# Query projections of a streaming encoder layer: whole fp32 weights and 132 fp32 tokens in place of split halves

## The chip, the cores and the metric

The kernel runs as one program on all 8 cores of one Trainium2 chip; cores 0 to 3 lie on one die, cores 4 to 7 on the other. Nothing is exchanged between cores: each works on its own 132 output tokens and up to 892 tokens before them that those may attend to. The metric is the device time in microseconds of the slowest core. A core has a matrix engine (PE, or TensorE; its weight loads are shown apart as PEld), a vector engine (DVE), a scalar engine (ACT), a general engine (POOL) and a queue that issues DMAs (SP). Each runs its own instruction list in order, and they wait for each other on semaphores.

## The reference, cut to what matters

One encoder layer: a feed-forward block, a token mixer with two kinds of attention heads, and a second feed-forward block. The change lies in the mixer's input projection, whose query columns are these:

```python
h = x + 0.5 * rms_norm(swiglu(rms_norm(x, ff1_pre_g), ...), ff1_post_g)
hn = rms_norm(h, mix_pre_g)                 # normalised, times the gain
p = hn @ w_in                               # 1024 x (3*512 + 3*512)
sb_q, sb_k, sb_v, d_q, d_k, d_v = split(p)  # stick-breaking heads, differential heads
z = einsum(sb_q, sb_k) * 64 ** -0.5         # scores
w = exp(log_sigmoid(z) + (reversed cumsum of log_sigmoid(-z)))
o = einsum(w, sb_v)                         # and a softmax difference for d_q, d_k, d_v
```

All of it is fp32.

## The kernel before, in words

A core holds 1024 token slots; the last 132 (slots Q0 = 892 to 1023, MQ = 132) are its own. Keys and values are projected for all 1024 slots, queries only for the 132. A projection unit is 128 output columns; there are 8 units, of which the first 4 are stick-breaking (two heads each) and the last 4 differential.

**Two ways to multiply in fp32.** Through most of the kernel, an fp32 operand is split into a high part rounded to the type fp32r and the remainder, its low part, so that a product is three fp32r matmuls (high x high, high x low, low x high). In the trace these have the type f32 too. The splitting of a weight piece (1024 x 128, one `raw` slot) takes ACT (`split_hi`, L1362: the high part `wh`) and then POOL (`split_lo`, L2462: `wl`, which overwrites `raw` in place). The small matmuls at the end of the kernel (second feed-forward block, L1223, L1245) multiply whole fp32 operands of 132 columns; the trace records each such matmul as two instructions.

**The query projection before** (`project`, L1053, its last branch): for each of 8 slices of the contraction one matmul with `wh` and one with `wl`, each against 264 columns, the 132 tokens' high and low parts side by side. So 16 matmuls of 264 columns, whose PSUM bank holds two halves. DVE (`query_evac`, L2103) copies one half to `qsum` (L2110), adds the other (L2112) and scales the sum into `qf` (L2120). ACT makes the query's high part (`q_high`, L1599: `qbh` or `qdh`), DVE its low part (`query_low`, L2122: `qbl` or `qdl`), and PE's scores (L875 to L877 with `qbh,kh`) need both.

**What sets the order.** Each engine's list is written out by hand. Projections fill PE between the stages of the attention (`UPFRONT`, `FILL`, `FILL_DIFF`). Weight pieces are loaded in the order of `MIX` into four slots (0 for K, 1 for Q, 2 and 3 for V), and split in that order at places given by `SPLIT_TICK` and by a few explicit calls.

**The start of the mixer**, where the change touches most engines: ACT splits the first query weight and copies the 132 tokens' residual rows to `hq` (L1583). POOL makes the first query weight's low part, waits for the last sum of squares (PE, L1027), and clears four query tiles (L2474, semaphore `zeroed`). DVE waits for that before it evacuates the first key projection (`kf`, L2101), splits a value weight (L1878), adds cached keys (L565), makes the first values (L2139, L2151) and the first query. PE meanwhile goes on with the second half of K, eight transposes (L1267), the first query projection, a value tile, the first scores, two value tiles, the next scores and then the first suffix sums (L1097, which need `spl`, L2268, on DVE). The values in this list need the second V piece, whose low part POOL makes (L2465).

Of the kernel before, what the change touches and what calls it, by code (L numbers as in the profile page):

```python
# [27 lines left out]
P = 128  # L28
# [10 lines left out]
MQ = 132  # L39
# [110 lines left out]
for _p in MIX:  # L150
    _landed[SLOT[_p]] += 16
    LOADS[_p] = _landed[SLOT[_p]]
ORDER = {p: n for n, p in enumerate(MIX)}
DVE_MIX = [("V", 0, 0), ("V", 0, 1), ("K", 0), ("V", 1, 0)]
MIX_COUNT = {p: 1 + [q for q in MIX if (q in DVE_MIX) == (p in DVE_MIX)].index(p) for p in MIX}

SPLIT_TICK = {2: [("Q", 2)], 3: [("K", 2)], 6: [("Q", 3)], 7: [("K", 3)], 9: [("V", 2, 0), ("V", 2, 1)], 10: [("Q", 4)],
              11: [("K", 4)], 14: [("Q", 5)], 15: [("K", 5)], 16: [("V", 3, 0), ("V", 3, 1)]}

# [133 lines left out]
for _k in range(KC):  # L293
    ACT_BRIDGE += [("high", 0, _k)] + [("square", 1, _k + 3)] * (_k + 3 < KC)
    if _k == 5:
        ACT_BRIDGE += [("split", 0, ("K", 0))]
ACT_BRIDGE += [("root", 1, 0)] + [("high", 1, k) for k in range(KC)] + [("split", 1, ("Q", 0))]


def build_program(nc):  # L300
# [25 lines left out]
    with ctx:  # L326
# [91 lines left out]
        kh, kl = at("kh", [P, SLOTS], F32R), at("kl", [P, SLOTS], F32R)  # L418
        qsum, qf = at("qsum", [P, MQ], F32), at("qf", [P, MQ], F32)

# [18 lines left out]
        diff_end = where[0]  # L439
        where[0] = max(diff_end, sb_end)  # L440
        assert where[0] <= 224 * 1024, where[0]

# [18 lines left out]
        def sem(name):  # L461
            return ctx.enter_context(nc.semaphore(name))
# [26 lines left out]

        v0_full, v0_lo, p_full, q_raw, q_hi, q_lo, k_added, k_hi, k_lo, k_lo_v, v0_added, v_hi, v_lo, tail_hi, tail_lo = (  # L490
            sem(n) for n in ("v0_full", "v0_lo", "p_full", "q_raw", "q_hi", "q_lo", "k_added", "k_hi", "k_lo", "k_lo_v", "v0_added",
                             "v_hi", "v_lo", "tail_hi", "tail_lo"))
        p_free = [sem("p_free0"), sem("p_free1")]

        q_half, hg_ready = (sem(n) for n in ("q_half", "hg_ready"))

# [34 lines left out]
        def free_sem(item):  # L531
            return p_free[INDEX[item] % 2]
# [58 lines left out]
        def gain_of(g):  # L591
            return gains[:, KC * g:KC * g + KC]
# [287 lines left out]
        def _(pe):  # L880
# [172 lines left out]
            def project(item, part=0, parts=1):  # L1053
                kind, bank = item[0], proj_bank(item)
                if part == 0:
                    if INDEX[item] >= 2:
                        pe.wait_ge(free_sem(item), INDEX[item] // 2)
                    for piece in [("V", item[1], j) for j in range(2)] if kind == "V" else [(kind, item[1])]:
                        pe.wait_ge(mix_ready_v if piece in DVE_MIX else mix_ready, MIX_COUNT[piece])
                todo = [(k, n) for k in range(KC) for n in ((0, 2) if kind == "Q" else range(3))]  # L1060
                for k, n in todo[part * len(todo) // parts:(part + 1) * len(todo) // parts]:
                    wa, xa = ((wh, xh), (wh, xl), (wl, xh))[n]
                    if kind == "V":
                        out, lhsT, rhs = bank[:, 0:PAIR], xa[:, k, item[2] * P:(item[2] + 1) * P], wa[:, 2:4, k, :]
                    elif kind == "K":
                        out, lhsT, rhs = bank, wa[:, SLOT["K", item[1]], k, :], xa[:, k, half(item[2])]
                    else:
                        out, lhsT, rhs = bank[:, 0:MQ2], wa[:, SLOT["Q", item[1]], k, :], x[:, :, k, Q0:SLOTS]
                    last = pe.matmul(out, lhsT, rhs, start=(k, n) == todo[0], stop=(k, n) == todo[-1])  # L1069
                if part == parts - 1:  # L1070
                    last.then_inc(p_full, 1)
# [287 lines left out]
        def _(act):  # L1359
# [239 lines left out]
            def q_high(unit):  # L1599
                act.wait_ge(q_raw, unit + 1)  # L1600
                if unit > SB_UNITS + 1:
                    act.wait_ge(ds_full, 3 * (unit - SB_UNITS - 1))
                elif 2 <= unit < SB_UNITS:
                    act.wait_ge(z_full, PER_UNIT * (unit - 1))
                if unit < SB_UNITS:
                    for h in range(2):
                        r = slice(HD * h, HD * h + HD)
                        last = act.activation(qbh[r, unit % 2, h, :], qf[r, :], ACT.Copy)
                else:
                    last = act.activation(qdh[:, unit % 2, :], qf[:], ACT.Copy)  # L1610
                last.then_inc(q_hi, 1)
# [8 lines left out]
            def tail_high(unit):  # L1620

                act.wait_ge(q_raw, unit + 1)
                act.activation(qth[0:HD, 0:TAIL], qf[0:HD, P:MQ], ACT.Copy)
                act.activation(qth[HD:P, TAIL:2 * TAIL], qf[HD:P, P:MQ], ACT.Copy).then_inc(tail_hi, 1)
# [29 lines left out]
            evac_high(finished(0, 0), True)  # L1654
            for p in MIX[6:8]:
                split_hi(p)
            for tick in range(TICKS):
# [84 lines left out]
            for e in range(3):  # L1742
# [17 lines left out]
                evacuate(FILL_DIFF[e][3])  # L1760
                if e == 0:
                    split_hi(("Q", 6))
                if e == 1:
                    split_hi(("Q", 7))

# [52 lines left out]
        def _(dve):  # L1818
# [284 lines left out]
            def query_evac(unit):  # L2103

                item = ("Q", unit)
                dve.wait_ge(p_full, INDEX[item] + 1)
                bank = proj_bank(item)
                if unit:
                    dve.wait_ge(q_raw, unit)
                dve.tensor_copy(qsum[:], bank[:, MQ:MQ2]).then_inc(q_half, 1)  # L2110
                dve.wait_ge(q_half, unit + 1)
                dve.tensor_tensor(qsum[:], bank[:, 0:MQ], qsum[:], ALU.add).then_inc(free_sem(item), 1)  # L2112
                dve.wait_ge(free_sem(item), INDEX[item] // 2 + 1)
                if unit:
                    dve.wait_ge(q_lo, unit)
                if unit > SB_UNITS:
                    dve.wait_ge(tail_lo, unit - SB_UNITS)

                scale = HD ** -0.5 / (1.0 if unit < SB_UNITS else SLOPES[unit - SB_UNITS])
                dve.scalar_tensor_tensor(qf[:], qsum[:], scale, rstd[:, Q0:SLOTS], ALU.mult, ALU.mult).then_inc(q_raw, 1)  # L2120

# [292 lines left out]
        def _(pool):  # L2414
# [52 lines left out]

            split_lo(("Q", 0))
            pool.wait_ge(x_ready, NT * KC)
            pool.wait_ge(sums, summed_n(1, KC - 1))  # L2470
            pool.wait_ge(xh_ready, NT * KC)
            pool.wait_ge(hq_ready, 1)
            for q in (qbh, qbl, qth, qtl):
                pool.memset(q[:].bitcast(F32), 0.0).then_inc(zeroed, 1)  # L2474
# [7 lines left out]
            k_low(0, 1)  # L2482
            for p in MIX[6:8]:
                split_lo(p)

# [16 lines left out]
            for e in range(3):  # L2502
# [10 lines left out]
                k_low(SB_UNITS + e + 1, 1)  # L2513
                if e == 0:
                    split_lo(("Q", 6))
                if e == 1:
                    split_lo(("Q", 7))
                if e == 1:
# [150 lines left out]
```

## Time and profile before

| | |
|---|---|
| median of 3 runs | 1167.68 us (1167.43 to 1319.33) |
| profiled execution, its own time | 1168.45 us |
| span of its slowest core (core 1) | 1166.3 us |
| spans of the 8 cores | 1157.1 to 1166.3 us |
| PE busy on that core | 1119.0 us, 96% of the span |
| DVE, ACT, POOL busy | 57%, 36%, 22% |

The profile is of the slowest core of one execution; the trace holds all 8. Times inside it count from the span's start. The mixer's part that the change touches runs from about 739 to 990 us. "Granted clock" is the share of TensorE's full speed (2.4 GHz) that the chip granted; 0.50 is the lower of its two levels, 1.2 GHz. An idle time in brackets stands before the instruction, with the engine and line that ended it. PE matmuls are pipelined, so the duration of one is longer than the distance to the next; distances between starts are what a matmul costs in a stream.

### The profile page before, as it was taken

What the parts mean: (1) busy time and instruction counts of PE and PEld (TensorE: products, weight loads), DVE (VectorE), ACT (ScalarE), POOL (GpSimd) and SP (SyncE); (2) the same over time, 40 slices, a digit from 0 to 9 for tenths busy, and PEclk for the clock granted to TensorE, in tenths of its full rate; (3) what the DMA queues carried; (4) which work ended last, traced back from release to release, by engine and by line L of the source; (5) the groups of instructions that cost most, each with busy time, mean ns of one, the idle gap of its engine ahead of it and who ended that gap; (6) DMA issues with size and microseconds to landing.
All of it is one profiled execution on the core that took longest, in us unless ns stands there. A gap on an engine that the chain in (4) does not pass through costs nothing. (4 is left out here: it accounts for less than half of the span.)

```text
span 1166.3 us, 15593 instructions; the slowest of 8 cores (1157.1 to 1166.3 us)
## 1 busy us (share of the span) xinstructions
PE 1119.0 (96%) x6130; PEld 965.4 (83%) x6130; DVE 660.6 (57%) x970; ACT 423.3 (36%) x752; POOL 261.8 (22%) x182
## 2 busy tenths in 40 slices
PE   6889999999999999999999999989999999989996
PEld 5668888888888888888888876778999889889996
DVE  6766666666666666666666489666646444232202
ACT  7843333333333333333333255544545323220001
POOL 0132233332223333333333000222242322000001
PEclk9989999999999999999999999989999999999998
DMA  9411111111111111111111241311211310999940
GB/s 271 129 55 55 55 55 55 55 55 47 53 55 55 55 55 52 47 47 52 48 48 53 85 151 68 115 53 44 89 55 26 106 44 15 307 302 310 289 127 19
DMA packets 48392, 106.53 MB, mean 91 GB/s; under 512 B 5696, under 2 KB 18496, under 8 KB 48192
## 3 DMA queue, kind: packets, MB, share of 16 engines
q1 hardware_dynamic: 48320, 105.54, 29.2%
q8 instruction: 49, 0.80, 0.3%
q14 instruction: 23, 0.19, 0.1%
HBM read 103.39 MB, written 2.13 MB: 90 GB/s over the span
## 5 line engine op out<-in xcount | busy, mean ns | idle before, releaser
L875 PE MATMUL ps<-operands_a,op_hi 128*128 128x512 f32 x352 | 138.2, 392 | 10.5 <-DVE b L1861 10.5
L1832 DVE TENSOR_TENSOR op_lo<-op_sum,op_hi 128x512 fp32r<-128x512 f32 x118 | 90.8, 782 | 97.5 <-POOL op_sum L2435 96.3
L876 PE MATMUL ps<-operands_a,op_hi 128*128 128x512 f32 x352 | 137.6, 391 | 0.0
L877 PE MATMUL ps<-operands_a,op_lo 128*128 128x512 f32 x352 | 137.4, 390 | 0.0
L875 PE MATMUL ps<-hidden_r,wdh 128*128 128x512 f32 x320 | 125.6, 392 | 3.2 <-DVE wdl L1867 3.2
L2441 POOL TENSOR_TENSOR hidden<-hidden,rstd 128x512 f32<-128x512 f32 x44 | 70.2, 1596 | 258.8 <-ACT hidden L1469 258.8
L876 PE MATMUL ps<-hidden_r,wdh 128*128 128x512 f32 x320 | 125.5, 392 | 0.0
L877 PE MATMUL ps<-hidden_r,wdl 128*128 128x512 f32 x320 | 125.5, 392 | 0.0
L1979 DVE TENSOR_TENSOR y<-ps,y 128x1024 f32<-128x1024 f32 x72 | 87.8, 1219 | 53.9 <-PE ps L877 53.9
L1424 ACT ACTIVATE hidden<-ps 128x512 f32<-128x512 f32 x80 | 47.9, 599 | 183.0 <-PE ps L877 181.5
L1069 PE MATMUL ps<-x,wh 128*128 128x512 f32 (+1 forms) x320 | 97.8, 379 | 0.2 <-POOL wl L2465 0.2
L875 PE MATMUL ps<-operands_b,op_hi 128*128 128x512 f32 x240 | 93.5, 390 | 2.2 <-DVE op_lo L1832 2.2
L877 PE MATMUL ps<-operands_b,op_lo 128*128 128x512 f32 x240 | 93.4, 389 | 0.0
L876 PE MATMUL ps<-operands_b,op_hi 128*128 128x512 f32 x240 | 93.4, 389 | 0.0
L875 PEld LDWEIGHTS ps<-operands_a,op_hi 128*128 128x128 f32 x352 | 66.6, 189 | 24.3 <-DVE b L1861 10.5
L1223 PE MATMUL ps<-ym,w 128*128 128x132 f32 x704 | 81.2, 279 | 2.3 <-DVE ym L2374 2.3
L1223 PEld LDWEIGHTS ps<-ym,w 128*128 128x128 f32 x704 | 80.9, 193 | 2.5 <-issue 2.5
L877 PEld LDWEIGHTS ps<-operands_a,op_lo 128*128 128x128 f32 x352 | 66.5, 189 | 13.9
L876 PEld LDWEIGHTS ps<-operands_a,op_hi 128*128 128x128 f32 x352 | 66.6, 189 | 13.8
L1413 ACT ACTIVATE op_hi<-op_sum 128x512 fp32r<-128x512 f32 x118 | 73.5, 623 | 8.0 <-POOL op_sum L2435 7.7
L875 PEld LDWEIGHTS ps<-hidden_r,wdh 128*128 128x128 f32 x320 | 60.6, 189 | 16.2 <-issue 3.6
L2465 POOL TENSOR_TENSOR wl<-raw,wh 128x1024 fp32r<-128x1024 f32 x20 | 48.3, 2422 | 110.6 <-ACT wh L1364 110.6
(278 smaller groups left out, 2254.5 us busy)
## 6 DMA issues: line engine op xcount, KB each, us to landing
w<-wg SPq DMA_DIRECT2D x22, 512.0 KB, 8.1
w<-wu SPq DMA_DIRECT2D x22, 512.0 KB, 8.2
w<-wd SPq DMA_DIRECT2D x22, 512.0 KB, 6.1
wd_raw<-wd SPq DMA_DIRECT2D x80, 128.0 KB, 2.3
a_raw<-wg SPq DMA_DIRECT2D x22, 256.0 KB, 3.2
a_raw<-wu SPq DMA_DIRECT2D x22, 256.0 KB, 3.8
op_sum<-wg SPq DMA_DIRECT2D x20, 256.0 KB, 3.3
op_sum<-wu SPq DMA_DIRECT2D x20, 256.0 KB, 2.5
```

The source lines that it names most:

```text
L875: pe.matmul(out, wa, xa, start=start, stop=False, skip_group_check=True)
L876: pe.matmul(out, wa, xb, start=False, stop=False, skip_group_check=True)
L877: return pe.matmul(out, wb, xa, start=False, stop=stop, skip_group_check=True)
L1069: last = pe.matmul(out, lhsT, rhs, start=(k, n) == todo[0], stop=(k, n) == todo[-1])
L1223: last = pe.matmul(ps[:, gate_bank(c) + j, 0:MQ], w2[:, slot, k, :], ym[:, k, :], start=k == 0, stop=k == KC - 1)
L1413: act.activation(op_hi[:, op_slot(op), :, :], op_fp32(c, op), ACT.Copy).then_inc(op_hi_ready, 1)
L1424: act.activation(h_part(c, part), ps[:, PRODUCT[op][0], :], ACT.Copy).then_inc(copied, 1)
L1832: dve.tensor_tensor(op_lo[:, op_slot(op), :, :], op_fp32(c, op), op_hi[:, op_slot(op), :, :].bitcast(F32), ALU.subtract).then_inc(op_ready, 1)
L1979: dve.tensor_tensor(tiles2(y[:, d, :]), bank, tiles2(y[:, d, :]), ALU.add).then_inc(y_done, 1)
L2441: pool.tensor_tensor(g, g, rstd[:, tile(t)], ALU.mult).then_inc(scaled_silu, 1)
L2465: pool.tensor_tensor(wl[:, slot, :, :], raw[:, slot, :, :], wh[:, slot, :, :].bitcast(F32), ALU.subtract).then_inc(mix_ready, 1)
```

## The change: whole fp32 operands for the queries

The 132 tokens' normalised input is made once in fp32, `xq` = `hq` times the gain, by one POOL instruction. The query projection is then 8 matmuls of 132 columns, of the whole weight `raw` and `xq`. The query weights are split no more: 8 instructions of ACT and 8 of POOL go, and the table of split places loses its queries. The evacuation is one DVE instruction, which reads PSUM and scales. PE waits for `xq` and for the weight's DMA in place of the split.

```diff
-SPLIT_TICK = {2: [("Q", 2)], 3: [("K", 2)], 6: [("Q", 3)], 7: [("K", 3)], 9: [("V", 2, 0), ("V", 2, 1)], 10: [("Q", 4)],
-              11: [("K", 4)], 14: [("Q", 5)], 15: [("K", 5)], 16: [("V", 3, 0), ("V", 3, 1)]}
+SPLIT_TICK = {3: [("K", 2)], 7: [("K", 3)], 9: [("V", 2, 0), ("V", 2, 1)], 11: [("K", 4)], 15: [("K", 5)],
+              16: [("V", 3, 0), ("V", 3, 1)]}
...
-ACT_BRIDGE += [("root", 1, 0)] + [("high", 1, k) for k in range(KC)] + [("split", 1, ("Q", 0))]
+ACT_BRIDGE += [("root", 1, 0)] + [("high", 1, k) for k in range(KC)]
...
+        xq = at("xq", [P, KC, MQ], F32)
...
-                    for piece in [("V", item[1], j) for j in range(2)] if kind == "V" else [(kind, item[1])]:
+                    if kind == "Q":
+                        pe.wait_ge(xq_ready, 1)
+                        pe.wait_ge(raw_in[SLOT[item]], LOADS[item])
+                    for piece in {"V": [("V", item[1], j) for j in range(2)], "K": [("K", item[1])], "Q": []}[kind]:
...
-                todo = [(k, n) for k in range(KC) for n in ((0, 2) if kind == "Q" else range(3))]
+                todo = [(k, n) for k in range(KC) for n in range(1 if kind == "Q" else 3)]
...
-                        out, lhsT, rhs = bank[:, 0:MQ2], wa[:, SLOT["Q", item[1]], k, :], x[:, :, k, Q0:SLOTS]
+                        out, lhsT, rhs = bank[:, 0:MQ], raw[:, SLOT[item], k, :], xq[:, k, :]
...
-                dve.tensor_copy(qsum[:], bank[:, MQ:MQ2]).then_inc(q_half, 1)
-                dve.wait_ge(q_half, unit + 1)
-                dve.tensor_tensor(qsum[:], bank[:, 0:MQ], qsum[:], ALU.add).then_inc(free_sem(item), 1)
-                dve.wait_ge(free_sem(item), INDEX[item] // 2 + 1)
...
-                dve.scalar_tensor_tensor(qf[:], qsum[:], scale, rstd[:, Q0:SLOTS], ALU.mult, ALU.mult).then_inc(q_raw, 1)
+                dve.scalar_tensor_tensor(qf[:], bank[:, 0:MQ], scale, rstd[:, Q0:SLOTS], ALU.mult, ALU.mult).then_inc(free_sem(item), 1)
...
-            split_lo(("Q", 0))
             pool.wait_ge(x_ready, NT * KC)
             pool.wait_ge(sums, summed_n(1, KC - 1))
             pool.wait_ge(xh_ready, NT * KC)
             pool.wait_ge(hq_ready, 1)
+            times_gain(pool, xq, hq, gain_of(G_MIX_PRE), slice(0, KC)).then_inc(xq_ready, 1)
             for q in (qbh, qbl, qth, qtl):
                 pool.memset(q[:].bitcast(F32), 0.0).then_inc(zeroed, 1)
...
-            for p in MIX[6:8]:
-                split_lo(p)
+            split_lo(("K", 1))
```

The other edits are of the same kind: the splits of the second, seventh and eighth query weight go on both engines, the waits of ACT for the evacuated query name another semaphore, and the counts of split pieces leave the queries out.

**POOL at the start of the mixer**, from the four clears on; `wl<-raw,wh` is a weight's low part, `kl` a key's. Before, with the first query weight, then the second V piece, then the second K and Q:

```order
L2465 TENSOR_TENSOR wl<-raw,wh 128x1024
L2474 MEMSET qbh 128x528
L2474 MEMSET qbl 128x528
L2474 MEMSET qth 128x128
L2474 MEMSET qtl 128x128
L2478 TENSOR_TENSOR kl<-kf,kh 128x512
L2465 TENSOR_TENSOR wl<-raw,wh 128x1024
L2478 TENSOR_TENSOR kl<-kf,kh 128x512
L2465 TENSOR_TENSOR wl<-raw,wh 128x1024 x2
```

And now:

```order
L599 TENSOR_TENSOR xq<-hq,gains_sb 128x1056
L2468 MEMSET qbh 128x528
L2468 MEMSET qbl 128x528
L2468 MEMSET qth 128x128
L2468 MEMSET qtl 128x128
L2472 TENSOR_TENSOR kl<-kf,kh 128x512
L2459 TENSOR_TENSOR wl<-raw,wh 128x1024
L2472 TENSOR_TENSOR kl<-kf,kh 128x512
L2459 TENSOR_TENSOR wl<-raw,wh 128x1024
```

The first query weight's split stood ahead of POOL's wait for the last sum of squares; `xq` stands behind that wait and ahead of the four clears. Of the two splits at the end of the piece one is left, the second K.

**DVE, the first query**, between the first values (`values_102`, the high and low parts of V) and the query's low part. Before:

```order
L565 TENSOR_TENSOR kf<-kf,kadd 128x256
L2195 COPY row_rstd<-ps 128x8
L2198 TENSOR_TENSOR row_rstd<-row_rstd,keep 128x1
L2139 SCALAR_TENSOR_TENSOR vadd<-ps,row_rstd,vadd 128x256 x2
L2151 SCALAR_TENSOR_TENSOR values_102<-ps,row_rstd,values_102 128x256 x2
L2110 COPY qsum<-ps 128x132
L2112 TENSOR_TENSOR qsum<-ps,qsum 128x132
L2120 SCALAR_TENSOR_TENSOR qf<-qsum,rstd 128x132
L2151 SCALAR_TENSOR_TENSOR values_102<-ps,row_rstd,values_102 128x256 x2
L2127 TENSOR_TENSOR qbl<-qf,qbh 64x132 x2
```

And now:

```order
L567 TENSOR_TENSOR kf<-kf,kadd 128x256
L2189 COPY row_rstd<-ps 128x8
L2192 TENSOR_TENSOR row_rstd<-row_rstd,keep 128x1
L2133 SCALAR_TENSOR_TENSOR vadd<-ps,row_rstd,vadd 128x256 x2
L2145 SCALAR_TENSOR_TENSOR values_102<-ps,row_rstd,values_102 128x256 x2
L2114 SCALAR_TENSOR_TENSOR qf<-ps,rstd 128x132
L2145 SCALAR_TENSOR_TENSOR values_102<-ps,row_rstd,values_102 128x256 x2
L2121 TENSOR_TENSOR qbl<-qf,qbh 64x132 x2
```

Three instructions have become one; the others keep their order.

## Rows read from the trace of the kernel before

**Rows 1.** The page, part 1: busy us, share of the span, instructions of each engine.
```profile
PE 1119.0 (96%) x6130; PEld 965.4 (83%) x6130; DVE 660.6 (57%) x970; ACT 423.3 (36%) x752; POOL 261.8 (22%) x182
```

**Rows 2.** Spans of the two slowest cores, with the mean granted clock.
```profile
core 0: 1166.1 us, clock 0.988
core 1: 1166.3 us, clock 0.987
```

**Rows 3.** PE's waits on core 1, 740 to 775 us: total, times, longest.
```profile
PE ps L875 <- DVE qbl L2127: 1.6, 1, 1.6
```

**Rows 4.** PE's waits on core 0, 740 to 775 us.
```profile
PE ps L1069 <- POOL wl L2465: 1.6, 1, 1.6
...
PE ps L1069 <- DVE values L2151: 1.1, 1, 1.1
```

**Rows 5.** Core 1 by stretch: PE, PEld, DVE, ACT, POOL busy, then granted clock, DMA, GB/s.
```profile
768.00:773.00 5.00, 5.00 (x15) 4.09 (x15) 3.69 (x7) 3.00 (x5) 0.00 (x0) 0.50 0.02 3
```

**Rows 6.** The same stretch of core 0.
```profile
768.00:773.00 5.00, 3.69 (x21) 3.04 (x20) 3.48 (x8) 2.73 (x6) 0.00 (x0) 1.00 0.31 108
```

**Rows 7.** PE in order of time, core 1: start, duration, line, operands, idle time before.
```profile
767.30 0.59 PE L1097 MATMUL ps<-sph,tri 128*128 128x264 f32 x1 [3.18 <-DVE spl L2268]
...
773.55 0.29 PE L1097 MATMUL ps<-sph,tri 128*128 128x264 f32 x1
```

**Rows 8.** PE in order of time, core 0: first scores, first suffix sums, first carry.
```profile
759.74 0.29 PE L875 MATMUL ps<-qbh,kh 128*128 128x264 f32 x1
...
769.76 0.39 PE L1097 MATMUL ps<-sph,tri 128*128 128x264 f32 x1 [1.31 <-DVE spl L2268]
...
773.36 0.28 PE L1097 MATMUL ps<-sph,tri 128*128 128x264 f32 x1
```

**Rows 9.** PE, core 1: the second query projection's first matmul, and what follows it.
```profile
777.05 0.28 PE L1069 MATMUL ps<-x,wh 128*128 128x264 f32 x1
...
778.99 0.28 PE L875 MATMUL ps<-wth,values 128*128 128x264 f32 x1
```

**Rows 10.** Line L1223 alone (fp32, 132 columns): PE busy with records, PEld, clock, DMA.
```profile
1040.00:1100.00 60.00, 60.00 (x536) 60.00 (x535) 1.00 0.99 305
```

**Rows 11.** DVE, the query evacuation: ns shortest/median/longest, first and last start.
```profile
L2110 DVE COPY qsum<-ps x8: 284/293/296, 754.1 to 981.5; 128x132 f32<-128x132 f32 x8
L2112 DVE TENSOR_TENSOR qsum<-ps,qsum x8: 295/296/296, 754.4 to 981.8; 128x132 f32<-128x132 f32 x8
L2120 DVE SCALAR_TENSOR_TENSOR qf<-qsum,rstd x8: 295/297/565, 754.7 to 982.2; 128x132 f32<-128x132 f32 x8
```

**Rows 12.** POOL in order of time, core 1.
```profile
743.84 0.54 POOL L2474 MEMSET qbh<- 128x528 f32 x1 [1.19 <-PE ps L1027]
...
759.32 4.95 POOL L2465 TENSOR_TENSOR wl<-raw,wh 128x1024 fp32r<-128x1024 f32 x2 [4.20 <-ACT wh L1364]
...
966.27 1.95 POOL L2521 TENSOR_TENSOR hg<-hq,gains_sb 128x1056 f32<-128x1056 f32 x1
```

**Rows 13.** DVE in order of time, core 1.
```profile
745.24 0.69 DVE L2101 TENSOR_TENSOR kf<-ps,rstd 128x512 f32<-128x512 f32 x1 [5.73 <-POOL qtl L2474]
...
759.65 5.56 DVE L2148 TENSOR_TENSOR values<-vadd,values 128x256 fp32r<-128x256 f32 x4
```

**Rows 14.** ACT in order of time, core 0: the second V piece's high part.
```profile
753.15 1.06 ACT L1364 ACTIVATE wh<-raw 128x1024 fp32r<-128x1024 f32 x1 [2.20 <-DMA raw<-w_v]
```

**Rows 15.** POOL in order of time, core 0: that piece's low part, later two more splits.
```profile
754.29 2.37 POOL L2465 TENSOR_TENSOR wl<-raw,wh 128x1024 fp32r<-128x1024 f32 x1 [3.06 <-ACT wh L1364]
...
761.44 4.93 POOL L2465 TENSOR_TENSOR wl<-raw,wh 128x1024 fp32r<-128x1024 f32 x2 [3.48 <-ACT wh L1364]
```

**Rows 16.** DVE in order of time, core 0: cached keys, the query's low part, values.
```profile
753.21 0.43 DVE L565 TENSOR_TENSOR kf<-kf,kadd 128x256 f32<-128x256 f32 x1
...
757.52 0.90 DVE L2127 TENSOR_TENSOR qbl<-qf,qbh 64x132 fp32r<-64x132 f32 x2
...
764.45 3.22 DVE L2148 TENSOR_TENSOR values<-vadd,values 128x256 fp32r<-128x256 f32 x4
```

More of the change, by code:

```diff
@@ L152 @@
     LOADS[_p] = _landed[SLOT[_p]]
-ORDER = {p: n for n, p in enumerate(MIX)}
+SPLIT = [p for p in MIX if p[0] != "Q"]
+ORDER = {p: n for n, p in enumerate(SPLIT)}
 DVE_MIX = [("V", 0, 0), ("V", 0, 1), ("K", 0), ("V", 1, 0)]
-MIX_COUNT = {p: 1 + [q for q in MIX if (q in DVE_MIX) == (p in DVE_MIX)].index(p) for p in MIX}
-SPLIT_TICK = {2: [("Q", 2)], 3: [("K", 2)], 6: [("Q", 3)], 7: [("K", 3)], 9: [("V", 2, 0), ("V", 2, 1)], 10: [("Q", 4)],
-              11: [("K", 4)], 14: [("Q", 5)], 15: [("K", 5)], 16: [("V", 3, 0), ("V", 3, 1)]}
+MIX_COUNT = {p: 1 + [q for q in SPLIT if (q in DVE_MIX) == (p in DVE_MIX)].index(p) for p in SPLIT}
+SPLIT_TICK = {3: [("K", 2)], 7: [("K", 3)], 9: [("V", 2, 0), ("V", 2, 1)], 11: [("K", 4)], 15: [("K", 5)],
+              16: [("V", 3, 0), ("V", 3, 1)]}
 HIDDEN = D_FF // P
@@ L418, in build_program @@
         kh, kl = at("kh", [P, SLOTS], F32R), at("kl", [P, SLOTS], F32R)
-        qsum, qf = at("qsum", [P, MQ], F32), at("qf", [P, MQ], F32)
+        qf = at("qf", [P, MQ], F32)
         hg_at = where[0]
@@ L488, in build_program @@
             sem(n) for n in ("gate_done", "scaled_silu", "d1_full", "silu_done", "h_done", "hh_done", "hl_done", "y_done"))
-        v0_full, v0_lo, p_full, q_raw, q_hi, q_lo, k_added, k_hi, k_lo, k_lo_v, v0_added, v_hi, v_lo, tail_hi, tail_lo = (
-            sem(n) for n in ("v0_full", "v0_lo", "p_full", "q_raw", "q_hi", "q_lo", "k_added", "k_hi", "k_lo", "k_lo_v", "v0_added",
+        v0_full, v0_lo, p_full, q_hi, q_lo, k_added, k_hi, k_lo, k_lo_v, v0_added, v_hi, v_lo, tail_hi, tail_lo = (
+            sem(n) for n in ("v0_full", "v0_lo", "p_full", "q_hi", "q_lo", "k_added", "k_hi", "k_lo", "k_lo_v", "v0_added",
                              "v_hi", "v_lo", "tail_hi", "tail_lo"))
         p_free = [sem("p_free0"), sem("p_free1")]
-        q_half, hg_ready = (sem(n) for n in ("q_half", "hg_ready"))
+        xq_ready, hg_ready = (sem(n) for n in ("xq_ready", "hg_ready"))
         z_full, zs_ready, u_ready, e_ready, l_ready, sp_ready, sph_ready, spl_ready = (
@@ L1599, in q_high @@
             def q_high(unit):
-                act.wait_ge(q_raw, unit + 1)
+                act.wait_ge(free_sem(("Q", unit)), INDEX["Q", unit] // 2 + 1)
                 if unit > SB_UNITS + 1:
@@ L1620, in tail_high @@
             def tail_high(unit):
-                act.wait_ge(q_raw, unit + 1)
+                act.wait_ge(free_sem(("Q", unit)), INDEX["Q", unit] // 2 + 1)
                 act.activation(qth[0:HD, 0:TAIL], qf[0:HD, P:MQ], ACT.Copy)
@@ L1654, in _ @@
             evac_high(finished(0, 0), True)
-            for p in MIX[6:8]:
-                split_hi(p)
+            split_hi(("K", 1))
             for tick in range(TICKS):
@@ L1760, in _ @@
                 evacuate(FILL_DIFF[e][3])
[L1761 to L1764, printed above, removed]
             turned_out(2, 0)
@@ L2108, in query_evac @@
                 if unit:
-                    dve.wait_ge(q_raw, unit)
-                dve.tensor_copy(qsum[:], bank[:, MQ:MQ2]).then_inc(q_half, 1)
-                dve.wait_ge(q_half, unit + 1)
-                dve.tensor_tensor(qsum[:], bank[:, 0:MQ], qsum[:], ALU.add).then_inc(free_sem(item), 1)
-                dve.wait_ge(free_sem(item), INDEX[item] // 2 + 1)
-                if unit:
                     dve.wait_ge(q_lo, unit)
@@ L2482, in _ @@
             k_low(0, 1)
-            for p in MIX[6:8]:
-                split_lo(p)
+            split_lo(("K", 1))
             for tick in range(TICKS):
@@ L2513, in _ @@
                 k_low(SB_UNITS + e + 1, 1)
[L2514 to L2517, printed above, removed]
                 if e == 1:
```

## The prediction, as it was put on record

> **What bounds the kernel now.** I began with the busy times of the page: PE works for 1119.0 us, 96% of the span, and no other engine reaches 60% [rows 1]. So the change is worth what it takes from PE's own instructions, and what it takes from or adds to PE's waits; time that ACT, POOL or DVE save beside a busy PE is worth nothing by itself.
>
> Next I looked at the cores, since the slowest one counts. Cores 0 and 1 end within 0.2 us of each other [rows 2]. A gain on one of them alone is therefore hidden by the other, and I had to follow both.
>
> Third, PE's waits around the start of the mixer, where the change puts a new instruction on POOL. There the two cores differ. On core 1, PE waits 1.6 us for the first query's low part [rows 3] and 3.18 us for `spl` [rows 7], after which its clock is at 0.50, that is 1.2 GHz [rows 5]. On core 0 it waits 1.6 us for the low part of a value weight, 1.1 us for a value evacuation [rows 4] and 1.31 us for `spl` [rows 8], and its clock stays at 1.00 [rows 6]. What the low clock costs can be read directly: from the first suffix sums to the first carry PE does the same work on both, in 773.55 - 767.30 = 6.25 us on core 1 [rows 7] and in 773.36 - 769.76 = 3.60 us on core 0 [rows 8], so 2.65 us.
>
> **The change part by part.**
>
> *The matmuls.* The second query projection's 16 matmuls of 264 columns take 778.99 - 777.05 = 1.94 us of the PE stream [rows 9], 0.121 us each. The new form, fp32 with 132 columns, is what L1223 runs: 536 records in 60.00 us without a gap, 0.112 us each [rows 10], two to a matmul. Eight matmuls are 16 records, 1.79 us. That is 0.15 us less per unit and **1.2 us less for the 8 units**, all of it on the path, since PE hardly waits there.
>
> The Trainium skill, page "FP8 and Floating Point Precision", section "TensorE Precision Notes", says that a true fp32 product takes four passes through the array. By that count 8 x 4 x 132 columns equal 16 x 264, both 4224, and the term would be 0 in place of 1.2 us. The trace agrees with the four passes (0.224 us for a matmul is about 528 columns at 2.4 GHz), but it charges the 264-column form more than its columns, and I take the rows.
>
> *The splits.* Eight ACT instructions and eight POOL instructions of about 2.47 us (4.95 us for two [rows 12]) go. PE waits on none of those eight. But they hold up DVE: on core 1 four value instructions take 5.56 us [rows 13] while POOL makes two splits from 759.32 on [rows 12]; of the same four on core 0 the longer part lies beside POOL as well, 3.22 us from 764.45 on [rows 15, 16]. DVE instructions with both inputs in SBUF wait there until POOL's instruction ends. One of those two splits is a query's and goes.
>
> *The evacuation.* A copy of 0.293 us and an add of 0.296 us go from each unit [rows 11], 0.59 us; the scaling (0.297 us) stays. Only in the first unit does PE wait at the end of this chain [rows 3]; in the others it has other tiles to do, and the gain there is 0.
>
> *The new instruction.* `xq` has the size and form of `hg`, 1.95 us on POOL [rows 12]. It stands behind the last sum of squares and ahead of the four clears, which begin at 743.84 [rows 12]; the removed split stood ahead of that wait, where POOL was idle, so nothing is given in exchange. DVE has been idle for 5.73 us and starts its first key evacuation as soon as the clears are done [rows 13]. So **DVE's chain starts 1.95 us later**. Less than that is excluded by the order; more is not, but with DVE idle nothing competes.
>
> *Core 1, the sum.* The first query is ready at most 1.95 - 0.59 = 1.36 us later. In `spl`'s chain one split of 2.47 us is missing, so `spl` comes 1.1 us earlier at that delay (2.5 if nothing of it got through). PE comes up to 1.36 us later and is released 1.1 us earlier: of 3.18 us some 0.7 is left. After a wait of 1.31 us core 0 kept its clock, so core 1 should keep it too: -2.65. Core 1: 1166.3 - 1.2 - 1.1 - 2.65 = 1161.4 us.
>
> *Core 0, the sum.* Here ACT waits 2.20 us for the second value weight to land [rows 14]; the 1.95 us disappear in that, and POOL still makes its low part from 754.29 to 756.66 [rows 15]. But DVE's add of cached keys moves from 753.21 [rows 16] to 755.2, into that instruction, and with both inputs in SBUF it waits: it ends near 757.0 in place of 753.64, 3.3 us later. The query's low part, ready at 758.42 before [rows 16], is ready at 758.42 + 3.3 - 0.6 = 761.1, and the scores that started at 759.74 without a wait [rows 8] **wait 1.4 us**. Then things come back: the 1.1 us wait for a value evacuation [rows 4] should go, as it stood behind the two splits. The one split that is left starts about 2.6 us later, since ACT's part of it is behind the same DVE chain; so it ends at 761.44 + 2.6 + 2.4 = 766.4, where two ended before (766.37 [rows 15]). DVE's four values then end at about 767.7 as before [rows 16], and the first suffix sums stay at 769.76. Core 0 gains the matmuls alone: 1166.1 - 1.2 = 1164.9 us. Bounds for this chain: 2.47 us better (the split doesn't move), or 1.4 us worse (nothing comes back).
>
> The slowest core is then core 0, 1.4 us below the 1166.3 of now. The profiled execution's own time was 1168.45 us, 2.15 above its span; it becomes 1167.05. The median of the runs is 0.77 below that execution, so I carry the difference over: 1167.68 - 1.4 = **1166.3 us**.
>
> **The rivals.**
>
> *Both cores gain.* If core 0's remaining split starts where the first of the two did, its `spl` chain is 2.47 us shorter: 1162.4 us on core 0, 3.9 below now, 1163.8 us. For it: POOL and ACT have less to do. Against it: on ACT's list that split stands behind value copies that wait for the delayed DVE.
>
> *Slower, by the clock.* On core 0 the 1.4 us wait is not given back, PE's wait ahead of the suffix sums grows, and the clock falls to 1.2 GHz as it does on core 1 now. Price: 1.4 + 2.65 - 1.2 = 2.85 us, 1168.95 us on core 0, which is 2.65 above now: 1170.3 us. It decides between the two waits that the rows show: 1.31 us on core 0 kept the clock [rows 6, 8], 3.18 us on core 1 was followed by the low one [rows 5, 7]. For it: DVE's chain is late by more than PE has slack. Against it: one split less is on POOL.
>
> *The passes are equal.* If the 132-column form costs in this stream what the 264-column form costs, the first term is 0 and core 0 stays at 1166.1: 1167.5 us. For it: L1223's 0.112 us is from a long run of one form, and each query projection stands between matmuls of the other type. Against it: nothing in the rows shows a price for the change of type.
>
> That the change does not do what it says I exclude: the instruction order has 8 matmuls `xq,raw` in each of 8 units.
>
> **How the numbers follow.** Forecast 0.50, both cores gain 0.22, slower by the clock 0.15, equal passes 0.13. The range holds the first, second and fourth: from 1162.8 (a little below the second, for core 1 and others that may differ) to 1169.2 us, half way into the third. What is left out is most of the 0.15. A change of 2%, about what a measurement of this kernel can tell from no change, is 23 us; no case comes near it: faster 0.01, same 0.98, slower 0.01.
>
> **What would show it.** In the changed kernel's profile: the query matmuls at 0.112 us a record, 1.79 us a unit (else the first term is wrong); `xq` at about 1.95 us and the first key evacuation that much later; no DVE instruction for `qsum`; on core 1 a wait ahead of the suffix sums well under 3.18 us and a clock of 1.00 behind it; on core 0 a new wait of about 1.4 us ahead of the first scores, no wait for a value evacuation, and suffix sums as late as before. The prediction is wrong if the clock falls on core 0, if `xq` takes longer, or if the first value weights land at another time.

## The result, and the profile after

The changed kernel takes 1163.69 us (median of 7 executions, 1161.16 to 1163.94); the ratio to the kernel before is **0.9962, with a 95% interval of 0.9946 to 0.9978**. Run again later beside other kernels it took 1163.25 us, ratio 0.9961 (0.9948 to 0.9974). So it is faster by about 4.4 us, which is less than 2% and yet well outside the noise. The prediction said 1.4 us. (Medians, ratios and the figures on cores' spans below leave out executions in which a whole die ran slower.)

The page after, busy time by engine:

```profile
PE 1115.1 (96%) x6130; PEld 962.2 (83%) x6130; DVE 653.6 (56%) x954; ACT 415.8 (36%) x744; POOL 245.9 (21%) x175
```

PE's busy time fell by 3.9 us against [rows 1], each time on the slowest core, and its share stayed at 96%. POOL and ACT lost 15.9 and 7.5 us, which by itself buys nothing. The slowest core is now core 5; core 0 is 1.8 us below it and core 1 is 5.9 us below:

```profile
core 0: 1160.3 us, clock 0.990
core 1: 1156.2 us, clock 0.992
...
core 5: 1162.1 us, clock 0.988
```

PE in order of time, core 0 and then core 1. Each list starts with the core's first key projection in the mixer and ends with the first product of attention weights and values; between those two I count the **opening stretch**, which the change touches most:

```profile
720.40 1.02 PE L1074 MATMUL ps<-x,wh 128*128 128x512 f32 x2
...
754.71 0.47 PE L1074 MATMUL ps<-wh,x 128*128 128x256 f32 x2 [1.52 <-POOL wl L2459]
...
758.75 0.36 PE L877 MATMUL ps<-qbh,kh 128*128 128x264 f32 x1 [0.93 <-DVE qbl L2121]
...
767.19 0.39 PE L1102 MATMUL ps<-sph,tri 128*128 128x264 f32 x1 [1.00 <-DVE spl L2262]
```

Core 1:

```profile
714.52 1.02 PE L1074 MATMUL ps<-x,wh 128*128 128x512 f32 x2
...
761.29 0.39 PE L1102 MATMUL ps<-sph,tri 128*128 128x264 f32 x1 [0.99 <-DVE spl L2262]
...
768.36 1.96 PE L1074 MATMUL ps<-xq,raw 128*128 128x132 f32 x16
770.07 0.37 PE L877 MATMUL ps<-wth,values 128*128 128x264 f32 x1
```

Before, cores 0 and 1 had different waits [rows 3, 4, 7, 8]. Now they have the same three, and so have the other six: the opening stretch is 55.51 to 55.57 us on all eight, where it was 56.4 to 59.9. On core 1 it was 59.9 us:

```profile
719.08 1.02 PE L1069 MATMUL ps<-x,wh 128*128 128x512 f32 x2
...
778.99 0.28 PE L875 MATMUL ps<-wth,values 128*128 128x264 f32 x1
```

Core 1 by stretch, from the first suffix sums to the first product of weights and values, before and after (the number ahead of the DMA share is the granted clock). As many matmul records, 52, took 11.68 us and now take 8.78 us, at the full clock; compare [rows 5]:

```profile
767.30:778.98 11.68, 11.68 (x52) 10.11 (x53) 5.13 (x9) 3.00 (x5) 0.73 (x1) 0.75 0.05 21
```

After:

```profile
761.29:770.07 8.78, 8.78 (x52) 7.79 (x53) 5.12 (x9) 3.00 (x5) 0.72 (x1) 1.00 0.07 27
```

What POOL and then DVE do there in order of time, core 0 after:

```profile
745.18 1.95 POOL L599 TENSOR_TENSOR xq<-hq,gains_sb 128x1056 f32<-128x1056 f32 x1 [77.64 <-PE ps L1029]
...
761.40 2.41 POOL L2459 TENSOR_TENSOR wl<-raw,wh 128x1024 fp32r<-128x1024 f32 x1 [3.53 <-ACT wh L1369]
```

DVE:

```profile
748.46 0.69 DVE L2101 TENSOR_TENSOR kf<-ps,rstd 128x512 f32<-128x512 f32 x1 [7.64 <-POOL qtl L2468]
...
752.99 1.85 DVE L567 TENSOR_TENSOR kf<-kf,kadd 128x256 f32<-128x256 f32 x1
...
754.95 0.16 DVE L2192 TENSOR_TENSOR row_rstd<-row_rstd,keep 128x1 f32<-128x1 f32 x1
...
760.99 0.43 DVE L2223 TENSOR_SCALAR u<-zs 128x528 f32<-128x528 f32 x1
...
761.73 3.37 DVE L2142 TENSOR_TENSOR values<-vadd,values 128x256 fp32r<-128x256 f32 x4
```

One split of weights is left on POOL beside DVE's four value subtractions, which take 3.37 us in place of 5.56 [rows 12, 13]. From the first product of weights and values to the first gate and up matmul, core 1 takes 249.32 us instead of 250.24. On core 0 this part took 250.25 us and now takes 247.65, but most of that is not the change's: near 1000 us every core's PE is idle for 1.98 us, and the mean granted clock of the 6 us behind that is 0.72 on some cores and 1.00 on others. In the kernel before this part takes mostly 250.2 us with the drop and 248.6 without, in the changed one 249.3 and 247.6. Core 0 had the drop in the first profile and not in this one; core 5, now the slowest, has it.

### The profile page after: what moved, and what is told of

Same layout as the page of the kernel before. It is cut to its first block and busy times, and to the rows that moved or that the text cites. A ratio compares the mean times of both kernels' runs of the same rounds, so it can differ in the third digit from the quotient of the medians.

```text
span 1162.1 us, 15555 instructions; the slowest of 8 cores (1156.1 to 1162.1 us)
## 1 busy us (share of the span) xinstructions
PE 1115.1 (96%) x6130; PEld 962.2 (83%) x6130; DVE 653.6 (56%) x954; ACT 415.8 (36%) x744; POOL 245.9 (21%) x175
## 5 line engine op out<-in xcount | busy, mean ns | idle before, releaser
L1979 DVE TENSOR_TENSOR y<-ps,y 128x1024 f32<-128x1024 f32 x72 | 87.7, 1218 | 53.8 <-PE ps L879 53.8
L1074 PE MATMUL ps<-x,wh 128*128 128x512 f32 x256 | 80.6, 396 | 0.3 <-POOL wl L2459 0.3
L877 PEld LDWEIGHTS ps<-hidden_r,wdh 128*128 128x128 f32 x320 | 60.5, 189 | 16.1 <-issue 3.6
L1074 PE MATMUL ps<-wh,x 128*128 128x256 f32 x384 | 70.3, 284 | 1.5 <-POOL wl L2459 1.5
```

The lines of the kernel that those rows point to most:

```text
L877: pe.matmul(out, wa, xa, start=start, stop=False, skip_group_check=True)
L1979: dve.tensor_tensor(tiles2(y[:, d, :]), bank, tiles2(y[:, d, :]), ALU.add).then_inc(y_done, 1)
```

## The experiments

My theory after the result (A): the query-weight splits that POOL makes later in the mixer cost nothing, but the one that stood beside DVE's four value subtractions set PE's wait of 3.2 us and, through it, the low clock; and which core is late differs from one execution to the next, so my sum for core 0 was a sum for an accident. The rivals: core 0 is late by itself, as predicted (B); the form of the matmul does it all (C); ScalarE's share or the amount of work does it (E, F).

**The kernel before, once more.** No edit.

> The kernel before once more, for a second profile of it. Theory A (which core is late is a matter of the execution): the cores start the mixer at other times than in the first profile, core 0 is not again the last of the eight to start it, and the late landing of the second pair's value weights (2.20 us of waiting on ScalarE, core 0) stands on another core or on none. Theory B (the prediction's: core 0 is late by itself): core 0 starts the mixer last again at about 722 us, waits about 2.2 us for the value weights, and from its first mixer matmul to its first product of weights and values takes about 56.5 us, against 58 to 60 on most others. The time is 1166.5 to 1168.5 us under both.

Measured: 1167.5 us, ratio 0.9984 (0.9958 to 1.001). PE in order of time, the first key projection of core 0:

```profile
716.40 1.02 PE L1069 MATMUL ps<-x,wh 128*128 128x512 f32 x2
```

That of core 6:

```profile
720.70 1.02 PE L1069 MATMUL ps<-x,wh 128*128 128x512 f32 x2
```

In the first profile core 0 began the mixer last of all, at 722.27 us. Here it begins at 716.40, core 6 is the last, and core 4 ends last. The latest value weights are on core 2, and core 2 alone has the pattern of waits that cores 0 and 4 had. ACT there, the split of these weights:

```profile
749.08 1.06 ACT L1364 ACTIVATE wh<-raw 128x1024 fp32r<-128x1024 f32 x1 [2.25 <-DMA raw<-w_v]
```

DVE there:

```profile
757.45 2.62 DVE L2229 TENSOR_SCALAR u<-zs 128x528 f32<-128x528 f32 x1
...
760.38 3.22 DVE L2148 TENSOR_TENSOR values<-vadd,values 128x256 fp32r<-128x256 f32 x4
```

Core 0 now waits 3.19 us ahead of the suffix sums, as core 1 did in [rows 7]; ahead of that it and core 1, where ACT waited 1.73 and 1.49 us for these weights, wait for the same two things as core 0 in [rows 4] (0.99 and 1.09 us on core 0). Every execution also lists its cores' spans. In 53 of the kernel before, cores 0 to 7 were the slowest 8, 7, 4, 7, 6, 6, 8 and 7 times, and core 0's mean span, 1161.3 us, is the least of the eight (mean of all 1161.7). B is refuted.

**The matmul form alone.** The query weights are split as before, into a spare tile:

```diff
+ out = spare[:] if piece[0] == "Q" else wl[:, slot, :, :]
- pool.tensor_tensor(wl[:, slot, :, :], raw[:, slot, :, :], ...
+ pool.tensor_tensor(out, raw[:, slot, :, :], ...
```

> The change with the query weights still split by ScalarE and GpSimd as before, into a spare tile that nothing reads; TensorE waits for the splits. So only the form of the matmul, the copy xq and the evacuation are changed. Theory A (two separate gains: 0.14 us for each of eight query projections, and GpSimd's second split no longer beside VectorE's four value subtractions): the first gain stays, 1.1 us; the wait before the first suffix sums is about 3.2 us again on most cores and the granted clock falls to 0.50 behind it; first mixer matmul to first product of weights and values 57 to 60.5 us instead of 55.56, time 1165.5 to 1168. Theory C (the matmul form alone brings the gain): that stretch stays near 55.6 us and the time near 1163.7.

Measured: 1166.3 us, 0.9976 (0.9949 to 1.0002). Core 0 in order of time, POOL:

```profile
760.14 2.57 POOL L2466 TENSOR_TENSOR spare<-raw,wh 128x1024 fp32r<-128x1024 f32 x1
```

DVE:

```profile
758.11 5.55 DVE L2148 TENSOR_TENSOR values<-vadd,values 128x256 fp32r<-128x256 f32 x4
```

PE:

```profile
765.75 0.59 PE L1103 MATMUL ps<-sph,tri 128*128 128x264 f32 x1 [3.18 <-DVE spl L2268]
```

The opening stretch is 57.8 to 59.3 us; the rest of the mixer is as short as in the change (249.33 on core 1). So the matmul form gives its 0.9 us after the stretch, and not what the change gains inside it: on cores 0 and 1 the stretch is 3.7 us longer here than in the change. C is refuted.

**The splits alone left out.** The old matmuls and additions; only unit 0's query weights are split, and the other units multiply with them:

```diff
+ SPLIT = [p for p in MIX if p[0] != "Q" or p[1] == 0]
- ORDER = {p: n for n, p in enumerate(MIX)}
+ ORDER = {p: n for n, p in enumerate(SPLIT)}
```

> The kernel before with sixteen matmuls of 264 columns and the addition of the halves, but only the first query weights are ever split; units 1 to 7 multiply with unit 0's halves (so their queries are not those of the reference). Theory A: no split of query weights beside the four value subtractions, so the wait before the first suffix sums falls from 3.2 to about 1 us and no clock of 0.50 follows; no xq on GpSimd, so the first key evacuation is not 1.95 us later. First mixer matmul to first product of weights and values 54 to 56 us; from there to the end of the mixer 250.3 us with, 248.7 without a fall of the clock at about 1001 us, as before; time 1163 to 1165. Theory C: 58 to 60 us for the first stretch and about 1167.5.

Measured: 1162.97 us, 0.9948 (0.9925 to 0.9971). The wait ahead of the suffix sums is 0.98 to 1.00 us on every core, the stretch 54.6 to 55.7 us, as A had it. Without the new form the kernel gains as much as with it, within the intervals.

**One split moved, nothing removed.** The kernel before, and POOL waits for the first `spl` ahead of the second query split:

```diff
- for p in MIX[6:8]:
-     split_lo(p)
+ split_lo(("K", 1))
+ pool.wait_ge(spl_ready, 1)
+ split_lo(("Q", 1))
```

> The kernel before, with one thing moved: GpSimd makes the low half of the second query weights after the low half of the first suffix terms is there, not beside VectorE's four value subtractions. All splits, the sixteen matmuls and the addition of the halves stay. Theory A: the wait before the first suffix sums goes from 3.19 to about 1.0 us and no clock of 0.50 follows; first mixer matmul to first product of weights and values 54.5 to 56 us instead of 56.4 to 59.9, and the time, with TensorE's 1.0 us of longer query projections still there, about 1163.5 to 1165, against 1167.9 for the kernel before. Theory E (what helps is that the split is not done at all: the work of ScalarE and GpSimd, wherever it stands): 57 us or more, and over 1166 us, since all the work is still there.

Measured: 1162.5 us, 0.9969 (0.9957 to 0.9981). Core 1 in order of time, POOL:

```profile
755.75 2.40 POOL L2465 TENSOR_TENSOR wl<-raw,wh 128x1024 fp32r<-128x1024 f32 x1 [4.21 <-ACT wh L1364]
761.55 2.40 POOL L2465 TENSOR_TENSOR wl<-raw,wh 128x1024 fp32r<-128x1024 f32 x1 [3.40 <-DVE spl L2268]
```

DVE:

```profile
756.08 3.35 DVE L2148 TENSOR_TENSOR values<-vadd,values 128x256 fp32r<-128x256 f32 x4
```

PE:

```profile
761.53 0.39 PE L1097 MATMUL ps<-sph,tri 128*128 128x264 f32 x1 [0.98 <-DVE spl L2268]
```

The stretch is 54.5 to 55.6 us, as A had it, and the time lies 1.0 us below A's range. All the work is still there, and the gain is that of the whole change, within the intervals. E is refuted: what counted was where that one POOL instruction stood.

**The other way round.** The change, with one more POOL subtraction in the place of the old split:

```diff
+ pool.wait_ge(w_hi, ORDER["K", 1] + 1)
+ pool.tensor_tensor(spare[:], raw[:, 0, :, :], wh[:, 0, :, :].bitcast(F32), ALU.subtract)
  split_lo(("K", 1))
```

> The change, with one GpSimd subtraction more, of the size of a weight split, into a spare tile, just ahead of the split of the second key weights: where the query split stood. ScalarE and everything else as in the change. Theory A: VectorE's four value subtractions take about 5.6 us instead of 3.4, the wait before the first suffix sums is 3.2 us again, the granted clock falls to 0.50 behind it on most cores, first mixer matmul to first product of weights and values 59.2 us instead of 55.56, time 1166 to 1167.5. Theory F (GpSimd's share alone does not do it, ScalarE's split of the query weights counts too): 56 to 57.5 us, no fall of the clock, time under 1165.5.

Measured: 1164.8 us, 0.9985 (0.9973 to 0.9997). Core 0 in order of time, DVE:

```profile
761.28 5.57 DVE L2143 TENSOR_TENSOR values<-vadd,values 128x256 fp32r<-128x256 f32 x4
```

PE:

```profile
768.94 0.39 PE L1103 MATMUL ps<-sph,tri 128*128 128x264 f32 x1 [3.19 <-DVE spl L2263]
```

Busy time and granted clock behind that wait, core 0:

```profile
768.94:779.32 10.38, 10.38 (x52) 8.96 (x53) 5.12 (x9) 3.00 (x5) 0.73 (x1) 0.84 0.06 24
```

The same on core 1, behind a wait of 3.17 us:

```profile
765.09:773.87 8.78, 8.78 (x53) 7.78 (x53) 5.11 (x9) 3.00 (x5) 0.72 (x1) 1.00 0.06 23
```

One POOL instruction brings the 5.6 us, the 3.2 us wait and, on five of eight cores, the low clock back. F is refuted by the stretch (57.7 to 60.5 us) and by the clock. By the time alone it is not: 1164.8 us lies below A's range and inside F's. Three cores kept the clock, against A's expectation, which may be the reason.

**`xq` on DVE.** `times_gain(pool, xq, ...)` goes; `times_gain(dve, xq, ...)` stands behind DVE's own wait for `hq`.

> The change, with xq computed by VectorE, which waits there 7.6 us with nothing to do, instead of GpSimd ahead of its four clears. Theory A (xq delays GpSimd and with it the first key evacuation, the second value weights' split and TensorE's wait of 1.52 us for it): that wait goes to below 0.4 us, first mixer matmul to first product of weights and values 54.0 to 54.6 us instead of 55.56, time 1162.2 to 1163 against 1163.7. Theory D (the next wait, for the low half of the first queries, takes its place): the wait of 0.93 us there grows to about 2 us, the stretch stays within 0.4 us of 55.56 and the time within 0.5 us.

Measured: 1162.0 us, 0.9929 (0.9896 to 0.9962). DVE of core 0 in order of time:

```profile
741.83 1.26 DVE L599 TENSOR_TENSOR xq<-hq,gains_sb 128x1056 f32<-128x1056 f32 x1 [0.74 <-ACT hq L1588]
...
751.61 2.56 DVE L567 TENSOR_TENSOR kf<-kf,kadd 128x256 f32<-128x256 f32 x1
```

POOL and then DVE of core 5:

```profile
748.08 2.52 POOL L2460 TENSOR_TENSOR wl<-raw,wh 128x1024 fp32r<-128x1024 f32 x1 [2.96 <-ACT wh L1369]
```

```profile
748.51 2.11 DVE L2193 TENSOR_TENSOR row_rstd<-row_rstd,keep 128x1 f32<-128x1 f32 x1
```

The stretch is 53.6 to 55.2 us. The cores differ again: with DVE 2.0 us earlier, the landing of the value weights decides once more (ACT waits 1.24 us for it on core 0). Between A and D: 2.0 us of the 55.56 are won on the best core, 0.3 us on the worst. The time is a little below A's range; A's wait of below 0.4 us is met on three of eight cores, and D's wait of about 2 us on none.

**The second key split held back as well.** `xq` on DVE, and `pool.wait_ge(spl_ready, 1)` ahead of `split_lo(("K", 1))`.

> The change with xq on VectorE, and with GpSimd's split of the second key weights, which TensorE needs 20 us later, held back until the first suffix terms' low half is there. Theory A: VectorE's four value subtractions take about 1.4 us instead of 3.4, so the wait of 1.0 us before the first suffix sums goes; first mixer matmul to first product of weights and values 52.6 to 54.3 us, against 53.6 to 55.3 with xq on VectorE alone and 55.56 in the change; time 1161 to 1162, against 1162.2 and 1163.7. Theory G (the held-back split stretches a later VectorE instruction by as much, or the wait is another's): within 0.4 us of xq on VectorE alone.

Measured: 1160.5 us, 0.9951 (0.9933 to 0.997). Core 0 in order of time, DVE:

```profile
754.62 1.42 DVE L2142 TENSOR_TENSOR values<-vadd,values 128x256 fp32r<-128x256 f32 x4
```

PE:

```profile
760.69 0.70 PE L1074 MATMUL ps<-x,wh 128*128 128x512 f32 x2 [0.87 <-POOL wl L2460]
```

The expectation was wrong in one point: these weights are needed right behind the first suffix sums, not 20 us later. The wait ahead of the suffix sums went, and 0.87 us of it came back as a wait for the held-back split itself. The stretch is 53.5 to 54.3 us, on average 53.8 against 54.4 with `xq` on DVE alone. The time is a little below A's range, but by the ratios, measured on different chips, the two kernels cannot be told apart, so G is not excluded.

**The past keys added later.** In addition, `add_past(dve, 0)` stands ahead of `query_evac(0)`.

> The kernel of the run before this one, and VectorE adds the past keys after the first values, not ahead of the copy of the row scales, where the addition took 1.85 to 2.56 us beside GpSimd's value-weight split instead of 0.43. Theory A: the value evacuations and the first query evacuation come 1 to 2 us earlier, TensorE's wait of 0.93 us for the first queries' low half goes; stretch 51.8 to 53.5 us, time 1160.3 to 1161.5. Theory G: the next VectorE instruction that reads two operands from SBUF (the row scales' product, 128 x 1) is held as long in its place, and the time does not change.

Measured: 1160.9 us, 0.9955 (0.9942 to 0.9969); the stretch is longer, 54.3 to 56.0 us. The next DVE instruction with two operands in SBUF, the 128 x 1 product, took 1.74 us in its place on core 1, and the wait for the first queries' low half was 1.78 us there. G holds, and it is a miss for A.

**The change again, and everything on DVE.** The second kernel has `xq`, the second value weights' second split and the second key split on DVE; the last stands behind the first `spl`:

```diff
- DVE_MIX = [("V", 0, 0), ("V", 0, 1), ("K", 0), ("V", 1, 0)]
+ DVE_MIX = [("V", 0, 0), ("V", 0, 1), ("K", 0), ("V", 1, 0), ("V", 1, 1), ("K", 1)]
...
  add_past(dve, 0)
+ split_mix(("V", 1, 1))
```

> The change itself once more, beside the next kernel on one chip. Theory A: 1162 to 1164 us, first key matmul of the mixer to first product of weights and values 55.5 us on all eight cores whichever of them start late. Theory B (core 0 is late by itself): core 0 is the last of the eight to start and to end.

> The change with xq, the second value weights' second split and the second key weights' split all on VectorE, the last one behind the first suffix terms' low half; GpSimd has only the clears and the low halves of the first keys left there. Theory A (what costs here is GpSimd's subtraction holding up VectorE, 2.4 us each, against about 1.4 us for the same on VectorE): the four value subtractions take 1.4 us, the addition of the past keys 0.43 us, the waits of 1.52, 0.93 and 1.00 us in the change shrink to under 1 us together, and the wait for the second key weights (0.87 us where GpSimd's split was held back) goes too; first key matmul to first product of weights and values 51.8 to 53.3 us, time 1159.5 to 1161.5. Theory G (VectorE becomes the late one: 2.7 us more of work ahead of the first values and the second scores): the wait for the first queries' low half grows to 1.5 us or more or the second scores come late, 53.6 us or more, time 1161.5 to 1163.

Measured: the change 1163.25 us, stretch 55.5 to 55.8 us, and five different cores were the slowest in its six executions. A holds, and B is refuted once more. Everything on DVE: **1160.17 us, 0.9937 (0.9923 to 0.9951)**. Core 1 in order of time, DVE:

```profile
747.12 0.42 DVE L567 TENSOR_TENSOR kf<-kf,kadd 128x256 f32<-128x256 f32 x1
747.46 1.22 DVE L1878 TENSOR_TENSOR wl<-raw,wh 128x1024 fp32r<-128x1024 f32 x1
...
755.56 1.42 DVE L2142 TENSOR_TENSOR values<-vadd,values 128x256 fp32r<-128x256 f32 x4
...
758.94 1.22 DVE L1878 TENSOR_TENSOR wl<-raw,wh 128x1024 fp32r<-128x1024 f32 x1
```

PE:

```profile
752.58 0.36 PE L877 MATMUL ps<-qbh,kh 128*128 128x264 f32 x1 [0.66 <-DVE qbl L2121]
```

DVE makes such a split in 1.2 us, half of POOL's 2.4, and PE does not wait for it. Of the change's three waits one of 0.66 us is left, and the stretch is 52.5 to 52.7 us on every core. A holds, and G is refuted. Each of the six executions of this kernel took less time than each of the six of the change beside it.

## Why the prediction was wrong

**The step that failed is "The slowest core is then core 0, 1.4 us below the 1166.3".** I had read two cores with different waits in one execution [rows 2 to 8], took the difference for a property of the cores, and let core 0's small gain hide core 1's large one. The difference belongs to the execution. It starts with the landing of the second value weights: in the two profiles of the kernel before, the three core-executions in which ACT waited some 2.2 us in total for them have core 0's pattern; the two with 1.73 and 1.49 us have core 0's first two waits and core 1's last; the other eleven, with 0.90 us or less, have core 1's. (That the landing causes it is read from these traces; no run moved the landing alone.) Core 0 was also the last to begin the mixer in that execution, by 2.35 us, which nothing in the program repeats. With the 3.2 us wait ahead of the suffix sums in thirteen of sixteen, and the low clock behind it in twelve, the slowest core of an execution is mostly one that gains about as core 1 does. The cores' spans agree: the mean span went from 1161.7 us (53 executions, on several chips) to 1158.2 (7 executions), 3.5 less, and the slowest of eight gained 4.7, from 1165.8 to 1161.1 on average. Beside each other on one chip (7 and 6 executions) the mean went from 1162.0 to 1158.3 and the slowest from 1165.4 to 1161.4. The standard deviation of the spans fell too, from 2.9 to 1.8 us. That this comes from the cores' one pattern is not shown: with everything on DVE, where the stretch is as even, it is 2.3 us.

**Core 1's sum** was about right: I had 1.2, 1.1 and 2.65 us, together 4.9 [rows 5 to 9]. Measured are 4.35 in the stretch and 0.92 after it, 5.3. The wait ahead of the suffix sums is 0.99 us where I had some 0.7, and the clock stays at 1.00.

**Core 0's sum** was 1.2 and is 1.9 (0.91 in the stretch, 0.95 to 1.0 behind it, like compared with like). Its span fell by 5.8 us between the two profiles, mostly by luck: it began the mixer 1.87 us earlier, and the drop of the clock near 1000 us, 1.65 us, stayed out. The wait ahead of the first scores came, 0.93 us for my 1.4, and the wait for a value evacuation went. But "the first suffix sums stay" failed: they come 46.79 us after the core's first key projection, where it was 769.76 - 722.27 = 47.49. I had the cached keys' addition end 3.3 us later and the remaining split start 2.6 us later. The split starts 1.83 us later, measured from the first key projection (761.40 - 720.40 against 761.44 - 722.27 [rows 15]), behind `u<-zs`, which is 0.43 us instead of 2.62.

**The matmuls** were under-sized a little. A unit's 16 records take 770.07 - 768.36 = 1.71 us, 0.107 us each, not the 0.112 of [rows 10]; against 1.94 [rows 9] that is 0.23 us, where I had 0.15. In the third unit nearly all of it goes into a wait for POOL's key split, and the fourth keeps 0.10 us (both on core 1), so the six units behind the stretch give 0.92 us. "The passes are equal" is out, and with it the count of columns that gave 0.

**`xq` and the evacuation** came as said: 1.95 us, the first key evacuation 28.06 us after the first key projection instead of 26.15, no `qsum`. But that delay also did something that I had not seen: it put DVE's chain behind the landing of the value weights on every core (ACT makes the two value splits without a wait). In the profiles of the three kernels that keep this delay, 32 core-executions, the two waits ahead of the suffix sums are the same on all cores (1.5 us, on one core 1.7, and 0.9), and with `xq` on DVE they differ again, so the delay is the likely reason why all eight are alike. On core 1 the first of these waits is new, and my sum did not have it. The prediction had named weights that land at another time as a sign that it is wrong; on core 0 they did, without ACT's 2.20 us of [rows 14].

**DVE held up by POOL** was the right mechanism, and it is worth more than the form of the matmul. The rows show it in both directions: 1.42 us for the four value subtractions with no POOL split beside them, 3.35 to 3.37 with one, 5.55 to 5.58 with two. The Trainium skill, page "SBUF — State Buffer", section "SBUF: two separate sides", says that DVE and GpSimd share a pair of ports as an exclusive lock which the first comer keeps for its whole instruction, when DVE has two inputs in SBUF (against a GpSimd instruction that reads SBUF) or runs in a two-port mode. The trace agrees, even for 128 x 1 elements: 0.16 us became 2.11 us, up to the end of POOL's 2.52 us.

**The rival "Both cores gain"** had the time, 1163.8 us, at a chance of 0.22, but by luck. Its condition, that core 0's split starts where the first of two did, was not met (1.83 us later), and core 0's sum gained 1.9 us, not its 3.9; the time came from the cores with core 1's waits. "Slower, by the clock" did not occur: from the first suffix sums to the first product of weights and values the granted clock is 1.00 in all 16 core-executions of the change that were profiled.

## What to carry to other kernels

When one program runs on many cores and one execution shows two of them with different waits, run the same kernel again, or read all cores, before summing along one core: count the patterns, since the slowest is drawn from the commonest. Before paying for a new form of an operation, look for where a GpSimd instruction stands beside VectorE instructions with two SBUF operands; one wait that moves it gave here as much as the whole rewrite. A delay can make the cores alike, by putting a chain behind a transfer whose landing varies, but here it made none faster: without it (`xq` on DVE) the stretch was shorter on every core.

## What was not expected of the hardware

The clock behind PE's wait is not decided by the wait alone. Over twelve profiles of eight cores, PE waited 3.17 to 3.22 us ahead of the first suffix sums 29 times. In 24 of these the mean granted clock from there to the first product of weights and values was 0.74 to 0.86, and this part took 10.25 to 11.72 us; in five, with the same wait, and beside cores with the same work, it was 1.00, and this part took 8.7 to 9.0. Of the 67 with a wait of at most 1.32 us none shows a fall. Where the clock fell, it lost 1.3 to 1.7 or about 2.7 us. The second place, near 1000 us, is alike: behind the same idle time of 1.98 us the mean granted clock of the next 6 us was 0.72 or less in 62 of the 96 core-executions and 1.00 in 34. What decides at either place stays open.

The spans of the cores differ by 6 to 10 us within each of these twelve executions, mostly for reasons ahead of the mixer (the first key projection begins at 711.6 to 722.3 us over these profiles). So the time of such a program is the largest of eight draws, in the kernel before about 4 us above their mean, in the change about 3, and it gains from less spread too.
